# A hybrid trunk layer on one core: 16x16 diagonal blocks in the recurrence's inverse, jobs moved to VectorE, and spare TensorE products at three waits

## The chip, the core and the metric

The kernel runs on one core of a Trainium2 chip. The core has four engines with instruction streams of their own that this text speaks of: TensorE (PE in the rows; its weight loads are PEld), VectorE (DVE), ScalarE (ACT) and GpSimd (POOL). SyncE (SP) issues most of the DMAs. The metric is the device time of one execution in microseconds; of several runs the median is taken. Beside it stands one profiled execution, from which all rows come.

## The reference

One layer of a diffusion trunk, for 128 context tokens and 512 latent tokens with shared parameters, all in float32 with a model width of 2048: a modulation vector from the condition, a normalised input, one combined projection into neighbourhood attention, spatial gating and a two-directional recurrence, one output projection, and 16 experts of a gated feed-forward layer. The part that the change touches most is the recurrence, 16 heads of 64 in two directions:

```python
def step(S, xs):
    r_t, w_t, k_t, v_t, a_t, b_t = xs
    sa = jnp.einsum('bhvk,bhk->bhv', S, a_t)
    S = S * w_t[:, :, None, :] + sa[..., None] * b_t[:, :, None, :] + v_t[..., None] * k_t[:, :, None, :]
    return S, jnp.einsum('bhvk,bhk->bhv', S, r_t)
```

The kernel does it in chunks of 64 tokens. Within a chunk the removal term (a and b) asks for the inverse of a 64x64 triangular matrix for each head and chunk.

## The kernel before

The program runs in stages: modulation (to 102 us), projection (to 862), attention (to 976), recurrence (to 1470), then the output projection and the experts, whose weights are streamed for the rest of the time. Three places matter.

**Recurrence, `block_rwkv` (L1132).** A unit u is one head pair (two heads, 64 partitions each) in one direction; there are NU = 16 units, each with NCK = 10 chunks of CK = 64 tokens. The work of a unit is spread over several lines of a hand-written plan, `plan(u)` (L1152): line u holds, for unit u+1, the products w, a and s0 of the decay and rate (L1481), the scan and the exponents; for unit u the score jobs sc0 to sc4 and the token-order transposes bk and vt; for unit u-1 the inverse; and in its slots, filled by `spread_out` (L1179), the chunk-by-chunk stages pw, u and z of units u-2 and u-3. Every engine walks the same lines in order and takes the items that are its own; TensorE runs `run_job` and `stage` (L1458 is the line on which nearly all products are recorded), VectorE empties the banks and does turns, the scan and the paddings, GpSimd runs its own order, `for u in range(NU + 4)`.

The inverse goes so. When the five score jobs of a unit are emptied into sc by VectorE (L1681), SP writes the blocks out to scratch lb (L1295, two DMAs) and reads the 8x8 diagonal blocks of the matrices into blk, 16 partitions with 80 rows each (L1298). GpSimd solves them in place with 2 x (8 - 2) = 12 products and sums (`solve`, L1391 and L1393, then a memset of the diagonal, L1394). SP writes the result to scratch tb (L1303) and reads it into comp, 128 pieces of 320 bytes (L1305). `place` on GpSimd (L1404, one for each half of the chunks) puts the blocks onto the diagonal of tt. VectorE transposes tt into tm (turn0, turn1, L1673). Then three levels, 2, 3 and 4, double the block size each: TensorE multiplies (job x), VectorE empties into xm with a mask (L1688), TensorE multiplies (job d), VectorE adds into tt and transposes again (L1691, L1673), and the last level writes tw (L1696). Chunk stage u needs tw.

On GpSimd line u has: shift of unit u+1 (adds one to sg, L1346), place of u-1, front of u+1 (L1354 to L1364: hc, pq, qq, and kd in two operations, L1362 and L1364), the scaled r (L1368, which waits for ScalarE's exponent), solve of u, the spreading of u-1 (L1411), a decay product, and in odd lines the sum of two directions (L1417). The scan on VectorE (L1701) waits for shift. On SP, ahead of the blocks of each odd unit, stand ten loads for the next head pair (L1272 to L1279); the write of the blocks stands behind them in the queue.

**Projection, `block_projection`.** Each of 23 blocks of columns is made by products p1 to p7 of 16 matmuls (L732). In block 0 product p6 waits for sums that VectorE makes (L597 and L599).

**Attention and recurrence starts.** TensorE begins the attention by a wait for loads (`once`), the recurrence by a wait for loads (`once_in`, then the weights of the first units).

## Time and profile before

| | us |
| --- | --- |
| median of 3 runs | 2944.12 |
| lowest and highest | 2941.83, 2952.87 |
| the profiled execution, its own time | 2945.5 |
| its span (first to last instruction) | 2943.8 |
| TensorE busy in the span | 2691.4 (91%) |
| VectorE busy | 1306.2 (44%) |
| GpSimd busy | 485.5 (16%) |
| recurrence, 1046 to 1395 us: TensorE, VectorE, GpSimd busy of 349.0 | 331.2, 213.8, 223.9 |

The mean granted clock of TensorE over the whole span is 0.958 of full speed. A busy share over the whole span is a mean over stages with different limits, so the table gives the stretch of the recurrence apart. In a timeline row the first number is the start, the second how long the row's instructions took, "xN" how many instructions of one kind a row joins, and the bracket how long the engine was idle before and what ended that. TensorE's products are pipelined: the time of one job is read from its start to the next one's start.

### The profile page before, as it was taken

To read this page: it belongs to the slowest core of one execution; us is meant where nothing else is said; L and a number is where in the kernel's file an instruction comes from. 1 tells how busy PE (TensorE), PEld (TensorE's weight loads), DVE (VectorE), ACT (ScalarE), POOL (GpSimd) and SP (SyncE) were. 2 spreads that over 40 slices of the span, in tenths; PEclk is the share of its full clock that TensorE was granted. 3 is DMA by queue.
4 is the path that set the end of the run, shared out by engine and by line. 5 is a ranking of instruction groups with operands and counts; after the bars stand their busy time and mean duration, and the time that the engine had idled before them with its cause. 6 is when DMAs were issued, how large, how long until landed. Compare 5 with 4: busy or idle time off the path is not lost. (4 is left out here: it accounts for less than half of the span.)

```text
span 2943.8 us, 60987 instructions
## 1 busy us (share of the span) xinstructions
PE 2691.4 (91%) x26020; PEld 1538.1 (52%) x26020; DVE 1306.2 (44%) x2324; ACT 558.2 (19%) x1552; POOL 485.5 (16%) x654
## 2 busy tenths in 40 slices
PE   5699989999979599999889999999999999999996
PEld 1367767666657589998744444333333333333332
DVE  1667576676626466665323114422233232222333
ACT  2100011022005355555422111100000000000002
POOL 0104000000015466675131000000000000000000
PEclk8899999999989789999989999999999999999998
DMA  9567555544627312211098878899999999999999
GB/s 408 223 211 212 191 171 196 215 179 179 220 63 154 134 40 48 68 49 45 21 355 339 306 291 341 314 400 403 403 403 404 404 399 394 401 404 405 405 413 353
DMA packets 263749, 777.50 MB, mean 264 GB/s; under 512 B 99986, under 2 KB 161065, under 8 KB 195329
## 3 DMA queue, kind: packets, MB, share of 16 engines
q1 hardware_dynamic: 251216, 712.63, 64.2%
q0 software_dynamic: 11968, 61.92, 7.0%
q8 instruction: 152, 2.49, 0.3%
q14 instruction: 45, 0.36, 0.0%
q10 hardware_dynamic: 368, 0.10, 0.0%
HBM read 707.81 MB, written 66.77 MB: 263 GB/s over the span
## 5 line engine op out<-in xcount | busy, mean ns | idle before, releaser
L2276 PE MATMUL oe_ps<-experts_ring,tail_arena 128*32 128x512 f32 x4096 | 500.2, 603 | 43.2 <-DMA experts_ring<-in_w_up 43.1
L620 DVE SCALAR_TENSOR_TENSOR pj_macc<-pj_mring,head_cond_t,pj_macc 128x1024 f32<-128x1024 f32 x240 | 297.0, 1278 | 186.5 <-DMA pj_mring<-in_w_ada 186.5
L2276 PEld LDWEIGHTS oe_ps<-experts_ring,tail_arena 128*32 128x32 f32 x4096 | 150.7, 111 | 341.2 <-issue 340.1
L732 PE MATMUL pj_ps<-head_hT,head_ring_in 128*128 128x320 f32 x1104 | 312.1, 436 | 6.6 <-DVE head_hT L593 4.2
L2309 PE MATMUL oe_ps<-experts_ring,oe_hidt 128*32 128x512 f32 x2880 | 312.0, 592 | 0.0
L2284 PE MATMUL oe_ps<-experts_ring,tail_arena 128*32 128x512 f32 x2048 | 272.2, 598 | 0.0
L732 PEld LDWEIGHTS pj_ps<-head_hT,head_ring_in 128*128 128x128 f32 x1104 | 210.8, 191 | 96.0 <-DVE head_hT L593 6.6
L2648 DVE SCALAR_TENSOR_TENSOR oe_hid_s<-oe_hid_s,oe_gcol_s,oe_ps 128x512 f32<-128x512 f32 x16 | 12.0, 747 | 534.6 <-ACT oe_hid_s L2490 534.6
L2381 PE MATMUL oe_ps<-experts_ring,tail_arena 128*128 128x512 f32 x480 | 220.8, 609 | 17.4 <-DMA experts_ring<-in_w_out 12.9
L732 PE MATMUL pj_ps<-pj_t,pj_s 128*128 128x320 f32 x736 | 210.3, 439 | 7.0 <-DVE pj_t L599 7.0
L2309 PEld LDWEIGHTS oe_ps<-experts_ring,oe_hidt 128*32 128x32 f32 x2880 | 108.0, 110 | 201.0 <-issue 201.0
L2215 POOL DMA_INDIRECT scratch_ffn<-tail_arena,oe_tok x16 | 22.8, 1428 | 983.0 <-DVE tail_arena L2654 960.6
L732 PEld LDWEIGHTS pj_ps<-pj_t,pj_s 128*128 128x128 f32 x736 | 141.3, 193 | 72.8 <-issue 10.3
L2381 PEld LDWEIGHTS oe_ps<-experts_ring,tail_arena 128*128 128x128 f32 x480 | 91.8, 195 | 121.4 <-issue 112.1
L2284 PEld LDWEIGHTS oe_ps<-experts_ring,tail_arena 128*32 128x32 f32 x2048 | 76.9, 112 | 147.5 <-issue 147.5
L2559 DVE STREAM_TRANSPOSE tail_arena<-tail_arena 32x512 f32<-32x512 f32 x192 | 134.7, 702 | 24.4 <-DMA tail_arena<-scratch_h,oe_tok 17.9
L2490 ACT ACTIVATE oe_hid_s<-oe_ps 128x512 f32<-128x512 f32 x16 | 9.6, 597 | 675.2 <-PE oe_ps L2284 675.2
L496 POOL DMA_DIRECT2D scratch_z<-pj_stage x19 | 14.0, 736 | 689.8 <-DVE pj_stage L667 658.7
L571 ACT COPY pj_stage<-pj_ps 128x320 f32<-128x320 f32 x23 | 9.8, 425 | 602.7 <-PE pj_ps L732 602.7
L732 PE MATMUL pj_ps<-pj_t,head_ring_in 128*128 128x320 f32 x368 | 102.8, 432 | 0.0
L732 PE MATMUL pj_ps<-head_hT,pj_s 128*128 128x320 f32 x368 | 102.8, 432 | 0.0
L667 DVE TENSOR_TENSOR pj_stage<-pj_stage,pj_ps 128x320 f32<-128x320 f32 x161 | 75.5, 481 | 49.3 <-PE pj_ps L732 49.2
(414 smaller groups left out, 3952.7 us busy)
## 6 DMA issues: line engine op xcount, KB each, us to landing
experts_ring<-in_w_gate SPq DMA_DIRECT2D x128, 1024.0 KB, 23.9
experts_ring<-in_w_up SPq DMA_DIRECT2D x128, 1024.0 KB, 26.2
experts_ring<-in_w_down SPq DMA_DIRECT2D x128, 1024.0 KB, 22.6
experts_ring<-in_w_out SPq DMA_DIRECT2D x68, 1024.0 KB, 7.3
pj_mring<-in_w_ada SPq DMA_DIRECT2D x64, 1024.0 KB, 9.7
head_ring_in<-in_w_in SPq DMA_DIRECT2D x23, 2048.0 KB, 8.5
ada_ring<-in_w_ada SPq DMA_DIRECT2D x16, 2048.0 KB, 19.5
scratch_z<-pj_stage POOLq DMA_DIRECT2D x19, 640.0 KB, 8.0
```

Of the source, the lines that this page charges most:

```text
L496: pool.dma_start(z_d[ZROW[b]:ZROW[b] + 2].rearrange("g p t -> p g t"), stage[:, slot]).then_inc(out_sem[slot], 16)
L571: nc.scalar.copy(c_part(b, 0, 0), bank("p1", b)[:, 0:TH]).then_inc(p1c, 1)
L620: a = nc.vector.scalar_tensor_tensor(acc, w, scalar, acc, ALU.mult, ALU.add)
L667: nc.vector.tensor_tensor(dst, one, bank(name, b)[:, 0:TH], ALU.add).then_inc(done, 1)
L732: mm = pe.matmul(bank(name, b)[:, 0:TH], a[:, k, :], h[:, k, :], start=(k == 0), stop=(k == KH - 1))
L2215: pool.indirect_dma_start(out=ffn_rows, out_offset=bass.IndirectOffsetOnAxis(ap=tok[:, e:e + 1], axis=0), in_=y, in_offset=None, compute_o ...
L2276: pe.matmul(ps[32 * i:32 * i + 32, bank, :], xe[:, k, GROUPS[i % 2]], w[:, kk * DE + 512 * (i // 2):kk * DE + 512 * (i // 2) + 512], start ...
L2284: mm = pe.matmul(ps[32 * i:32 * i + 32, GB + 2, :], xe[:, k, GROUPS[2]], w[:, kk * DE + 512 * (i % 2):kk * DE + 512 * (i % 2) + 512], star ...
L2309: mm = pe.matmul(ps[32 * i:32 * i + 32, DB + c, :], hidt[:, k, rows], w[:, col * 512:(col + 1) * 512], start=start, stop=stop)
L2381: mm = pe.matmul(ps[:, banks(t) + h, :], rows, w[:, h * 512:(h + 1) * 512], start=(k == 0), stop=False)
L2559: tr = nc.vector.transpose(dst[32 * q:32 * q + 32, :, 32 * g:32 * g + 32], src[32 * g:32 * g + 32, :].rearrange("m (k p two) -> m k two p" ...
L2648: nc.vector.scalar_tensor_tensor(hid_s[:], hid_s[:], gcol_s[:], ps[:, GB + 1, :], ALU.mult, ALU.mult).then_inc(hid_done, 1)
```

## The change

**Blocks.** The solved diagonal blocks are 16x16 instead of 8x8. They lie on 80 partitions, one block each, instead of on 16; the solve has 2 x (16 - 2) = 28 operations of 14 to 56 elements a partition instead of 12 of 60 to 120. Level 2 goes, with its four jobs on TensorE, two emptyings, two additions and two transposes a unit; levels 3 and 4 stay. The block write has the same 1,280 rows of 256 bytes; the read into blk is 1,280 pieces of 64 bytes (32 before), the write to tb 80 rows of 1 KB (16 of 2,560 bytes), and the read into comp two DMAs of 640 pieces of 64 bytes (one of 128 of 320). The constants for level 3's mask go.

**Jobs moved to VectorE.** place (each half right before its turn), shift (right before the scan) and kd (in `removal`, before bb) leave GpSimd's order. SP's read into comp waits for the place of the unit before.

**Order.** In the plan turn0 goes from behind sc2 to behind sc3, turn1 from behind sc3 to behind sc4, and the jobs of the levels later.

**Spare products.** TensorE gets products whose results nobody reads: 12 of 320 columns between p1 and p6 of the projection's block 0; 16 of 256 columns ahead of the attention's first wait; in the recurrence 18 ahead of the first wait, 5 behind the first job a of unit 0 with index 1, 6 behind s0, 8 ahead of unit 0's first job x; and in the last line (u = NU + 2) one of 128 columns behind each stage u and z.

```diff
@@ block_projection, TensorE
                 if b == 0:
+                    for _ in range(12):
+                        pe.matmul(bank("p6", b)[:, 0:TH], a_part(b, 0, 0)[:, 0, :], b_part(0, 0)[:, 0, :], start=True, stop=True)
                     pe.wait_ge(t_ready, 2)
@@ block_attention, TensorE
+            for _ in range(16):
+                pe.matmul(Y[:, 0:2 * P], mask[:, 0, :], mask[:].rearrange("p d n -> p (d n)"), start=True, stop=True)
             pe.wait_ge(once, 16)
@@ block_rwkv
-    SB = 8
-    FIRST_LV, LAST_LV = 2, 4
+    SB = 16
+    NBK, STRIDE = 2 * NCK * CK // SB, SB * CK + SB
+    FIRST_LV, LAST_LV = 3, 4
...
-    MOVED, ZEROS = 5 * 16, NT * 16
+    MOVED, ZEROS = 6 * 16, NT * 16
...
-        blk, prod, comp = sb("blk", [2 * SB, 81 * SB]), sb("prod", [2 * SB, 12 * NCK]), sb("comp", [P, NCK, SB])
+        blk, prod, comp = sb("blk", [NBK, SB * SB + SB]), sb("prod", [NBK, SB * SB // 4]), sb("comp", [P, NCK, SB])
@@ SP
                 sp.wait_ge(moved, ZEROS + MOVED * u + 64)
-                sp.dma_start(comp[:].rearrange("p c k -> p (c k)"), tb_d.rearrange("g (i x) -> (g i) x", i=SB)).then_inc(moved, 16)
+                if u:
+                    sp.wait_ge(placed, 2 * u)
+                for h in range(2):
+                    src = tb_d[h * NBK // 2:(h + 1) * NBK // 2, :].rearrange("(c b) (i k) -> (b i) c k", c=NCK, k=SB)
+                    sp.dma_start(comp[HEADS[h]], src).then_inc(moved, 16)
@@ GpSimd, solve
-                    nc.gpsimd.tensor_tensor(part, t[:, rows, :, j:j + 1].to_broadcast(shape), t[:, j:j + 1, :, cols].to_broadcast(shape), ALU.mult).then_inc(tinit, 1)
+                    nc.gpsimd.tensor_tensor(part, t[:, rows, j:j + 1].to_broadcast(shape), t[:, j:j + 1, cols].to_broadcast(shape), ALU.mult).then_inc(tinit, 1)
@@ TensorE
+            spare_products(zo[:, 0], 18)
             pe.wait_ge(once_in, 4 * 16)
...
                 run_job(key)
-            for line in LINES:
+                spare_products(zo[:, 0], {"w": 0, "a": 5 * key[1], "s0": 6}[key[0]])
+            for u, line in enumerate(LINES):
+                if u == NU + 2:
+                    emptied(JOBS[-R:])
@@ VectorE
+            def place(v, b):
+
+                dve.wait_ge(moved, ZEROS + MOVED * (v + 1))
...
+                dve.wait_ge(act_ev, RANK[G["w", 1, v]])
+                nc.vector.tensor_scalar(sg[:], sg[:], 1.0, 1.0, ALU.add, ALU.mult).then_inc(shifted, 1)
                 dve.wait_ge(shifted, v + 1)
...
+                nc.vector.tensor_scalar(kd[:], ar[:], pp[:, 1:2], pp[:, 9:10], ALU.mult, ALU.add).then_inc(bk_done, 1)
+                dve.wait_ge(bk_done, 2 * v + 1)
+                nc.vector.tensor_tensor(kd[:], kd[:], kt[:], ALU.mult).then_inc(bk_done, 1)
                 nc.vector.scalar_tensor_tensor(bb[:], ar[:], 1.0, kk[:], ALU.add, ALU.mult).then_inc(cs_done, 1)
...
-                        dve.wait_ge(tinit, MADE + (STEPS + 3) * (u - 1) + STEPS + 1 + b + 1)
+                        place(u - 1, b)
+                        dve.wait_ge(placed, 2 * (u - 1) + b + 1)
                         turn(u - 1, b)
```

VectorE, one line of the steady recurrence from the scan to turn1, before (rw_cs is the scan's result, rw_sc the emptied scores, rw_st a chunk's state, rw_tm the turned tt):

```order
L1701 SCALAR_TENSOR_TENSOR rw_cs<-mixers_reset,rw_sg 128x640
L1681 TENSOR_TENSOR rw_sc<-rw_rot,mixers_mask 128x512 x2
L1744 SCALAR_TENSOR_TENSOR rw_st<-rw_zo,rw_ecp,rw_ste 128x64
L1681 TENSOR_TENSOR rw_sc<-rw_rot,mixers_mask 128x512
L1673 STREAM_TRANSPOSE rw_tm<-rw_tt 128x160
L1742 TENSOR_TENSOR rw_st<-rw_zo,rw_ecp 128x64
L1681 TENSOR_TENSOR rw_sc<-rw_rot,mixers_mask 128x512
L1673 STREAM_TRANSPOSE rw_tm<-rw_tt 128x160
L1688 TENSOR_TENSOR rw_xm<-rw_rot,mixers_kept 128x320
L1681 TENSOR_TENSOR rw_sc<-rw_rot,mixers_mask 128x512
```

The same line after the change (rw_sg<-rw_sg is the shift, rw_tt<-rw_comp the place):

```order
L1710 TENSOR_SCALAR rw_sg<-rw_sg 128x640
L1712 SCALAR_TENSOR_TENSOR rw_cs<-mixers_reset,rw_sg 128x640
L1690 TENSOR_TENSOR rw_sc<-rw_rot,mixers_mask 128x512 x2
L1759 SCALAR_TENSOR_TENSOR rw_st<-rw_zo,rw_ecp,rw_ste 128x64
L1690 TENSOR_TENSOR rw_sc<-rw_rot,mixers_mask 128x512
L1757 TENSOR_TENSOR rw_st<-rw_zo,rw_ecp 128x64
L1690 TENSOR_TENSOR rw_sc<-rw_rot,mixers_mask 128x512
L1678 TENSOR_TENSOR rw_tt<-rw_comp,mixers_kept 128x160
L1682 STREAM_TRANSPOSE rw_tm<-rw_tt 128x160
L1690 TENSOR_TENSOR rw_sc<-rw_rot,mixers_mask 128x512
L1678 TENSOR_TENSOR rw_tt<-rw_comp,mixers_kept 128x160
L1682 STREAM_TRANSPOSE rw_tm<-rw_tt 128x160
```

The first turn moves one score behind, the place stands ahead of it on the same engine, and the last score of the line stands behind both.

GpSimd between one unit's solve and the next, before (an odd line):

```order
L1394 MEMSET rw_blk 16x8x10
L1411 TENSOR_SCALAR rw_tw<-rw_tt,mixers_half 128x5x32 x2
L1375 TENSOR_TENSOR rw_ecp<-rw_ec 128x9
L1417 TENSOR_TENSOR rw_osum<-rw_of 128x640
L1346 TENSOR_SCALAR rw_sg<-rw_sg 128x640
L1404 TENSOR_TENSOR rw_tt<-rw_comp,mixers_kept 128x160 x2
L1354 TENSOR_TENSOR rw_hc<-rw_cs,mixers_halves 128x10
L1356 TENSOR_TENSOR rw_pq<-rw_cs,rw_hc 128x640
L1358 TENSOR_TENSOR rw_qq<-rw_pq,rw_sg 128x640
L1362 TENSOR_SCALAR rw_kd<-rw_ar,rw_pp 128x640
L1364 TENSOR_TENSOR rw_kd<-rw_kd,rw_kt 128x640
L1368 TENSOR_TENSOR rw_aq<-rw_rt,rw_e_in 128x10x64
```

After the change:

```order
L1396 MEMSET rw_blk 80x16
L1402 TENSOR_SCALAR rw_tw<-rw_tt,mixers_half 128x5x32 x2
L1377 TENSOR_TENSOR rw_ecp<-rw_ec 128x9
L1408 TENSOR_TENSOR rw_osum<-rw_of 128x640
L1360 TENSOR_TENSOR rw_hc<-rw_cs,mixers_halves 128x10
L1362 TENSOR_TENSOR rw_pq<-rw_cs,rw_hc 128x640
L1364 TENSOR_TENSOR rw_qq<-rw_pq,rw_sg 128x640
L1370 TENSOR_TENSOR rw_aq<-rw_rt,rw_e_in 128x10x64
```

Shift, the two places and the two operations of kd are gone from there.

## Rows read from the trace of the kernel before

**Rows 1.** Windows: length, then busy time and instructions of each engine, PEclk, DMA.
```profile
1046.00:1395.00 349.00, 331.20 (x9558) 315.56 (x9554) 213.84 (x488) 195.55 (x742) 223.85 (x328) 1.00 0.21 52
```

**Rows 2.** TensorE's timeline at a job of a level: start, length, line, operation.
```profile
1239.97 0.75 PE L1458 MATMUL rw_rot<-rw_tm,rw_near 64*64 64x32 f32 x20
1240.53 1.10 PE L1458 MATMUL rw_rot<-rw_aq,rw_bk 64*64 64x128 f32 x16
```

**Rows 3.** Timeline of SP's DMA issues, around units 2, 8 and 15.
```profile
1053.73 1.20 SPq L1295 DMA_DIRECT2D scratch_lb<-rw_sc  x2
...
1230.43 0.33 SPq L1303 DMA_DIRECT2D scratch_tb<-rw_blk  x1
1232.09 0.34 SPq L1305 DMA_DIRECT2D rw_comp<-scratch_tb  x1
...
1235.59 1.37 SPq L1279 DMA_DIRECT2D rw_sin<-in_state_wkv  x1
...
1238.15 0.59 SPq L1279 DMA_DIRECT2D rw_sin<-in_state_wkv  x1
...
1404.94 1.20 SPq L1295 DMA_DIRECT2D scratch_lb<-rw_sc  x2
...
1418.93 0.31 SPq L1303 DMA_DIRECT2D scratch_tb<-rw_blk  x1
1420.61 0.34 SPq L1305 DMA_DIRECT2D rw_comp<-scratch_tb  x1
```

**Rows 4.** GpSimd's timeline: kd at the start, units 8 and 15.
```profile
993.20 1.53 POOL L1364 TENSOR_TENSOR rw_kd<-rw_kd,rw_kt 128x640 f32<-128x640 f32 x1
...
1223.55 0.40 POOL L1391 TENSOR_TENSOR rw_prod<-rw_blk 16x60 f32<-16x60 f32 x1 [2.21 <-DMA rw_blk<-scratch_lb]
...
1234.15 2.19 POOL L1404 TENSOR_TENSOR rw_tt<-rw_comp,mixers_kept 128x160 f32<-128x160 f32 x2
...
1413.23 0.40 POOL L1391 TENSOR_TENSOR rw_prod<-rw_blk 16x60 f32<-16x60 f32 x1 [13.72 <-DMA rw_blk<-scratch_lb]
...
1416.13 0.43 POOL L1391 TENSOR_TENSOR rw_prod<-rw_blk 16x120 f32<-16x120 f32 x1
...
1418.06 0.29 POOL L1391 TENSOR_TENSOR rw_prod<-rw_blk 16x60 f32<-16x60 f32 x1
...
1422.37 1.00 POOL L1404 TENSOR_TENSOR rw_tt<-rw_comp,mixers_kept 128x160 f32<-128x160 f32 x2 [1.30 <-DMA rw_comp<-scratch_tb]
```

**Rows 5.** VectorE's timeline: the scan and last score of a line, unit 15's turn0.
```profile
1234.22 1.80 DVE L1701 TENSOR_TENSOR_SCAN rw_cs<-mixers_reset,rw_sg 128x640 f32<-128x640 f32 x1 [2.33 <-POOL rw_sg L1346]
...
1241.66 0.69 DVE L1681 TENSOR_TENSOR rw_sc<-rw_rot,mixers_mask 128x512 f32<-128x512 f32 x1 [0.41 <-PE rw_rot L1458]
...
1422.93 0.34 DVE L1673 STREAM_TRANSPOSE rw_tm<-rw_tt 128x160 f32<-128x160 f32 x1
```

**Rows 6.** DMA issues from 1000 to 1400 us: count, KB each, median us to landing.
```profile
rw_blk<-scratch_lb SPq DMA_DIRECT2D x15, 40.0 KB, 3.2
```

**Rows 7.** TensorE's timeline at the starts of projection, attention and recurrence.
```profile
122.60 7.21 PE L732 MATMUL pj_ps<-pj_t,pj_s 128*128 128x320 f32 x16 [6.97 <-DVE pj_t L599]
129.64 4.47 PE L732 MATMUL pj_ps<-head_hT,head_ring_in 128*128 128x320 f32 x16
...
873.40 0.48 PE L971 MATMUL at_ps<-at_ident,at_ck 128*128 128x128 f32 x1 [13.83 <-DMA at_ident<-scratch_ident]
...
983.09 2.43 PE L1481 MATMUL rw_rot<-rw_xwa,rw_wa 64*64 64x320 f32 x16 [12.13 <-DMA rw_sin<-in_state_wkv]
```

**Rows 8.** TensorE's timeline in the last line: first products of four chunks.
```profile
1454.91 0.33 PE L1458 MATMUL rw_zo<-rw_vtok,rw_bktok 64*64 64x64 f32 x4 [0.73 <-DVE rw_st L1744]
...
1457.72 0.33 PE L1458 MATMUL rw_zo<-rw_vtok,rw_bktok 64*64 64x64 f32 x4 [0.73 <-DVE rw_st L1744]
...
1464.41 0.48 PE L1458 MATMUL rw_zo<-rw_vtok,rw_bktok 64*64 64x64 f32 x4 [0.73 <-DVE rw_st L1744]
...
1468.05 0.48 PE L1458 MATMUL rw_zo<-rw_sc,rw_vtok 64*64 64x64 f32 x4 [0.73 <-DVE rw_st L1744]
```

More of the change, by code:

```diff
@@ L284, in recurrence_constants @@
             ch.link(nc.gpsimd.memset(half[rows, h:h + 1], 1.0 if h == g % 2 else 0.0))
[L285 to L287 removed]
+    for h in range(2):
+        ch.link(nc.gpsimd.tensor_scalar(kept[:, 4, h, :], join[:, 4, :], half[:, h:h + 1], None, ALU.mult))
     ch.link(nc.gpsimd.memset(kept[:, 5:7], 0.0))
@@ L1192, in timeline @@
     def timeline(u):
-        return spread_out(plan(u), both(chain(u - 3, BC, NCK), chain(u - 2, 0, BC)))
+        items = spread_out(plan(u), both(chain(u - 3, BC, NCK), chain(u - 2, 0, BC)))
+        if u == NU + 2:
+            return [i for item in items for i in ((item, "filler") if item[-1] in ("u", "z") else (item,))]
+        return items
     def decays_made(v):
@@ L1424, in _ @@
             for u in range(NU + 4):
-                if u + 1 < NU:
-                    shift(u + 1)
-                if 1 <= u <= NU:
-                    place(u - 1)
                 if u + 1 < NU:
@@ L1444, in _, with spare_products @@
         def _(pe):
+            def spare_products(bank, n, cols=2 * P):
+                for _ in range(n):
+                    pe.matmul(bank[:, 0:cols], mask[:, 0, :], mask[:].rearrange("p d n -> p (d n)")[:, 0:cols], start=True, stop=True)
+            spare_products(zo[:, 0], 18)
             pe.wait_ge(once_in, 4 * 16)
```

98 lines of the change are left out of this document (45 added, 53 removed).

## The prediction

> **What bounds the kernel now.** I read the windows of the stages first. The change touches the projection, the attention and the recurrence; what follows the recurrence is left as it is, so a microsecond saved ahead of it is a microsecond of the end. The recurrence from 1046 to 1395 us is TensorE's: it is busy 331.2 of 349.0 us at full clock, while VectorE, ScalarE and GpSimd are busy 196 to 224 us [rows 1]. One unit (a head pair in one direction) takes 27.0 us: the write of the score blocks is issued at 1053.73 for unit 2 and at 1404.94 for unit 15, and (1404.94 - 1053.73) / 13 = 27.02 [rows 3]. TensorE idles 17.8 us in 12.9 of them, 1.4 us each. Beside it runs a loop, and it is the thing to read: last score job emptied, two DMAs and a read back into blk, the solve on GpSimd, two DMAs into comp, place, turn0, and then the next unit's scores. In unit 15, where no other work disturbs it, write to solve takes 1413.23 - 1404.94 = 8.29, the solve 1418.93 - 1413.23 = 5.70, write of its result to read of it 1.68, and read to place 1.76 [rows 3, 4]. In the steady state the solve takes 1230.43 - 1223.55 = 6.88 [rows 3, 4]. The sum of the loop up to the place is thus 18.6 us, and the row of place says that it starts at 1234.15, 2.06 after comp's read was issued at 1232.09, while the next unit's last score is emptied only at 1241.66 + 0.69 [rows 3 to 5]. So before the loop has some microseconds to spare and TensorE sets the pace.
>
> **Steady recurrence, TensorE's side.** Level 2 goes: four jobs of 20 products a unit. One such job stands from 1239.97 to the next job's start at 1240.53, 0.56 us [rows 2]; four are 2.25 us, 36 us over sixteen units. If nothing else were late, the period would be 27.0 - 2.25 = 24.75, less a few tenths since the scan's wait for GpSimd (2.33 us in its row [rows 5]) also goes: 24.6.
>
> **Steady recurrence, the loop's side.** The solve has 28 small operations for 12, of 14 to 56 elements a partition (together 1,120) for 60 to 120. In the rows 60 elements took 0.29 and 120 took 0.43 [rows 4]: 0.0023 us an element and 0.15 to 0.17 fixed. 28 x 0.17 + 1,120 x 0.0023 = 7.3, with 27 gaps of about 0.07 (what unit 15's 5.70 us leave beside its 12 operations of 0.29 to 0.43 and a memset) and the memset: 9.6 us, 3.9 more than unit 15's 5.7. That the price holds for 80 partitions as for 16 no row shows; the bounds are 8.5 (all at the size of the smallest) and 11. The reading of comp goes from 128 pieces to 1,280 of 64 bytes in two DMAs. The nearest row is that of blk, 1,280 pieces, 3.2 us to landing [rows 6]; comp now has 1.76. I take 3.2, bounds 1.8 and 3.7 (a second issue on SP). Place goes to VectorE, before turn0: 0.4 (between turn0's 0.34 and half of the 1.00 for two on GpSimd), turn0 0.34, the last score 0.69 [rows 4, 5]: 1.43. Since the order now has the last score of a unit behind place0 and turn0 on VectorE, the loop closes there: 8.29 + S + 1.68 + 3.2 + 1.43 = 14.6 + S, where S is the solve beside other work. Steady units pay 6.88 - 5.70 = 1.18 for that today. VectorE's two passes of 640 columns that lie beside the solve keep their place before the end of a line, so I keep 1.2 though the solve is longer: S = 10.8 and a period of 25.4 us. Place, shift and kd on VectorE cost there about 0.8 + 0.6 + 1.4 (a bound of 3.1 by GpSimd's own prices, kd's product 1.53 among them [rows 4]); it loses two emptyings, two additions and two transposes of level 2, and is idle two fifths of the time, so they cost nothing beside the loop.
>
> **SP's queue.** Every second unit SP issues ten loads behind comp's read: 1232.09 to 1238.74, 6.65 us, of which one issue of 1.37 where its like took 0.59 is an outlier: 5.9 [rows 3]. A unit's next write is due 3.2 + 1.43 = 4.6 after comp's issue, and comp is now two issues (0.4 more): the write is 1.6 late in six of the fourteen periods. Today that queue has 3.6 us to spare (1238.74 against 1242.35). The mean period is 25.4 + 1.6 x 6/14 = 26.1, against 27.0: over 14 periods **-12.6 us**, with -33 (the period 24.6) and +15 (28.1, below) as bounds.
>
> **The start, the last units.** At the start of the recurrence TensorE waits 12.13 us for loads until 983.09 [rows 7]. GpSimd then has one unit's chain before it, and kd's two operations leave it, the product alone 1.53 [rows 4]: -2.4 with a bit over half as much for the other, less what 18 spare products (18 x 0.36 = 6.5 at the slow price, in that wait) may overrun it, 0 to 2.5. Unit 0's loop is not hidden: the solve's 3.9 and comp's 1.4 come on top, less the step from GpSimd to VectorE: together **+1**. In the last line the same 5.3 is paid for unit 15, whose turn0 is at 1422.93 [rows 5]; against it one level of three leaves a chain of jobs that wait for each other, at least its 2.25 of TensorE, at most twice that: -3.3. The fillers of the last line fit in its waits, 0.73 a chunk and more [rows 8]; a chunk takes 1457.72 - 1454.91 = 2.81 early in that line and 1468.05 - 1464.41 = 3.64 late in it, its products 0.48 for four instead of 0.33, the same step as in the projection's two prices [rows 8]. If the fillers keep that step away, three chunks, -2.5. Together **-0.5**.
>
> **The spare products elsewhere.** Projection: TensorE waits 6.97 us and then does 16 products in 7.21, where the next 16 take 4.47 [rows 7]. Twelve spare products (24 instructions, at most 24 x 7.21/16 = 10.8 at the slow price, 6.7 at the other) go into the wait. If the products are at the faster price at its end: **-2.7**; if not, 0, or the overrun of 3.8 against it. Attention: TensorE waits 13.83 us for a DMA until 873.40 [rows 7]. Sixteen spare products of 256 columns at the projection's slow price are 16 x 7.21/16 x 256/320 = 5.8 us, which the wait holds if they start at its beginning; they start behind the engine's change of stage, for which no row stands, and may outlast it by half, 2.9. What a warmer start gives back no row here prices; it is taken as at most the projection's 2.7. **-0.7**, between -2.7 and +2.9. The Trainium skill ("TensorE: Matmul & The Clock Gate", Part 1) tells of a cold level of 1.2 GHz and a warm one of 2.4; the two prices of 16 products here, 7.21 and 4.47, agree with a step between levels, and by it these 2.7 us would be the whole gain of that wait; nothing of the sum needs it.
>
> **Sum.** -12.6 + 1 - 0.5 - 2.7 - 0.7 = -15.5 against the profiled execution's 2945.5 (its span of 2943.8 and 1.7 around it): 2930. That execution is 1.4 us over the median of 2944.12, so I say **2929**. A measurement of this kernel tells about 0.5%, 15 us, from no change.
>
> **Rivals.** *TensorE keeps the pace.* If GpSimd's small operations cost less than my line (S near 9.5) and the queue's loads are done in time, the period is 24.6 and the whole -33 + 1 - 0.5 - 3.4: 2909. For it: 1.4 us of waits a unit remain even in 24.75, and the loop has slack today. Against it: 14.6 + 9.6 alone is 24.2.
> *The solve is stretched.* GpSimd's operations beside VectorE's wide passes take longer: two place operations took 2.19 beside the scan (which itself took 1.80) and 1.00 alone [rows 4, 5]. A solve of 9.6 instead of 5.7 lies beside the scan, too, and the shift, both now on VectorE: S = 9.6 + 1.2 x 9.6/5.7 + 1.2 = 12.8; period 27.4, 28.1 with SP's delay, over 14 periods +15, with the other terms +12: **2957, slower**. It decides from S = 11.7, where the period is 27.0 again. The Trainium skill ("GPSIMD Engine Reference", 1. Specifications) says that GpSimd's SBUF interface is shared with VectorE and contended by VectorE's instructions with two SBUF inputs; the pair of rows just named agrees, and by that rule place and kd's product on VectorE would be such instructions: it speaks for this rival.
> *The two sides cancel.* S near 11.5 and the spare products gain nothing: 2944, no change.
> *The change doesn't do what it says:* the clock stays at half through all three waits: the first sum without 2.7, 0.7 and 2.5: 2935.
>
> **Chances and range.** Forecast 0.43 (2918 to 2938, two thirds of it faster by over 0.5%); TensorE's pace 0.2; cancelled or clock unmoved 0.2; stretched solve 0.17. Faster by over 0.5%: 0.43 x 0.65 + 0.2 = 0.48; slower by over 0.5%: two thirds of the stretched solve, and what no case holds, 0.18; the rest, 0.34, within. The range leaves out the far half of both outer rivals: 2903 to 2957.
>
> **What the next profile shows.** The solve: 28 operations in 10 to 11 us; comp's read to place in 3.2; the period of the block writes alternating near 25.4 and 27; VectorE waiting at place for comp; TensorE's share of 1046 to 1395 falling though its work is less. If place never waits, the first rival is right; if the solve is over 11.7, the second. Projection's first 16 products after the wait at 4.4 instead of 7.2. What would make all of it wrong: an engine that this loop doesn't name (ScalarE's exponents behind GpSimd's later passes) closing the circle.

## The result

The changed kernel takes 2967.95 us (median of 6 runs, 2963.23 to 2979.29) against 2945.26 for the kernel before: a ratio of 1.0072, with a 95% interval of 1.0056 to 1.0089. It is slower by about 21 us where 16 less were forecast, and it ends above the range. The profiled execution took 2968.51 us (span 2966.5, mean granted clock 0.956 against 0.958).

Where the span's 22.7 us came from, by the starts of the stages in the two traces (the ends of banks and the first products of stages). The first five stretches add up to the output projection's first product, 1483.42 before, 1509.22 after; the last goes to the end of the span:

| stretch | before | after | change | predicted |
| --- | --- | --- | --- | --- |
| to the projection's last product | 859.58 | 860.79 | +1.2 | -2.7 |
| from there to the attention's last product | 111.38 | 114.76 | +3.4 | -0.7 |
| from there to the emptying of unit 1's last score | 56.15 | 61.06 | +4.9 | +1 |
| 14 periods of the recurrence | 377.8 | 391.7 | +13.9 | -12.6 |
| from unit 15's last score to the output projection | 78.50 | 80.91 | +2.4 | -0.5 |
| the streamed rest | 1460.4 | 1457.3 | -3.1 | 0 |

The windows of the steady recurrence, after, answer to [rows 1]. The columns are the stretch, its length, busy time and instructions of PE, PEld, DVE, ACT and POOL, granted clock, DMA share and GB/s. The second row is a stretch inside unit 5; the third and fourth go from the last score of unit 6 to that of unit 7, and from unit 9's to unit 10's:

```profile
1046.00:1395.00 349.00, 307.50 (x8050) 287.29 (x8050) 210.13 (x451) 185.40 (x704) 201.08 (x469) 0.94 0.23 53
1170.40:1173.80 3.40, 3.40 (x53) 3.40 (x50) 1.63 (x4) 0.85 (x5) 3.05 (x4) 0.50 0.34 43
1176.89:1202.83 25.94, 24.50 (x696) 22.96 (x692) 16.86 (x39) 15.61 (x60) 14.48 (x36) 1.00 0.30 75
1258.64:1289.66 31.02, 25.95 (x656) 24.50 (x652) 18.16 (x37) 14.80 (x58) 16.62 (x37) 0.89 0.25 61
```

TensorE's busy time fell from 331.2 to 307.5 of 349 us; its idle time rose from 17.8 to 41.5, and its clock, 1.00 before, now drops within the stretch. A unit takes longer than before: the block writes of units 2 and 15 are (1428.33 - 1065.77) / 13 = 27.9 apart, against 27.02 [rows 3]. SP's issues, after:

```profile
1065.77 1.28 SPq L1301 DMA_DIRECT2D scratch_lb<-rw_sc  x2
...
1140.15 1.29 SPq L1315 DMA_DIRECT2D rw_comp<-scratch_tb  x2
...
1147.31 1.37 SPq L1284 DMA_DIRECT2D rw_sin<-in_state_wkv  x1
1148.77 1.31 SPq L1301 DMA_DIRECT2D scratch_lb<-rw_sc  x2
...
1169.77 1.94 SPq L1315 DMA_DIRECT2D rw_comp<-scratch_tb  x2
...
1428.33 1.28 SPq L1301 DMA_DIRECT2D scratch_lb<-rw_sc  x2
...
1443.85 0.32 SPq L1309 DMA_DIRECT2D scratch_tb<-rw_blk  x1
```

The ten loads behind comp's issue at 1140.15 hold the queue until 1148.68; the write of unit 5, whose last score was emptied at 1147.19, is issued at 1148.77, 1.6 late, as reckoned. GpSimd's solve (to set beside [rows 4]; units 5 and 15):

```profile
1155.93 0.46 POOL L1393 TENSOR_TENSOR rw_prod<-rw_blk 80x14 f32<-80x14 f32 x1 [2.36 <-DMA rw_blk<-scratch_lb]
...
1157.71 0.25 POOL L1395 TENSOR_TENSOR rw_blk<-rw_blk,rw_prod 80x36 f32<-80x36 f32 x1
1158.05 0.81 POOL L1393 TENSOR_TENSOR rw_prod<-rw_blk 80x44 f32<-80x44 f32 x1
...
1165.43 1.39 POOL L1395 TENSOR_TENSOR rw_blk<-rw_blk,rw_prod 80x36 f32<-80x36 f32 x1
...
1168.04 0.77 POOL L1402 TENSOR_SCALAR rw_tw<-rw_tt,mixers_half 128x160 f32<-128x160 f32 x2
...
1434.36 0.21 POOL L1393 TENSOR_TENSOR rw_prod<-rw_blk 80x14 f32<-80x14 f32 x1 [12.84 <-DMA rw_blk<-scratch_lb]
```

Unit 15's solve, in which no operation is lengthened, takes from 1434.36 to the write of its result at 1443.85, 9.5 us. Unit 5's takes 12.1, and only then GpSimd spreads level 3's result into tw (L1402, with the wait for it on TensorE's line L1450). What that does to unit 5, on TensorE and then VectorE ([rows 2, 5] before):

```profile
1168.96 0.33 PE L1450 MATMUL rw_wu<-rw_wsb,rw_tw 64*64 64x64 f32 x4 [2.84 <-POOL rw_tw L1402]
1169.20 1.09 PE L1450 MATMUL rw_rot<-rw_aq,rw_bk 64*64 64x128 f32 x16
1170.33 1.90 PE L1450 MATMUL rw_rot<-rw_aq,rw_bk 64*64 64x128 f32 x16
```
```profile
1165.28 1.49 DVE L1712 TENSOR_TENSOR_SCAN rw_cs<-mixers_reset,rw_sg 128x640 f32<-128x640 f32 x1
...
1174.74 0.69 DVE L1690 TENSOR_TENSOR rw_sc<-rw_rot,mixers_mask 128x512 f32<-128x512 f32 x1 [1.65 <-PE rw_rot L1450]
1175.34 0.32 DVE L1678 TENSOR_TENSOR rw_tt<-rw_comp,mixers_kept 128x160 f32<-128x160 f32 x1
...
1176.19 0.69 DVE L1690 TENSOR_TENSOR rw_sc<-rw_rot,mixers_mask 128x512 f32<-128x512 f32 x1 [0.15 <-PE rw_rot L1450]
```

TensorE waits 2.84 us for the spreading, the next score jobs run late and one at half clock (1.90 instead of 1.09), and VectorE, which has place behind sc3 in its order, reaches it at 1175.34, 5.57 after comp's read was issued. It does not wait there: comp had landed at 1173.39. So the solve delays the next unit a second time in this unit, through the spreading behind it. Four of the 14 periods have such a wait.

Four others have a longer one, which starts at SP's loads: VectorE's kd reads what they bring, and behind kd stands xm, for which TensorE waits. Between units 9 and 10, on VectorE and then TensorE:

```profile
1262.74 0.61 DVE L1718 TENSOR_SCALAR rw_kd<-rw_ar,rw_pp 128x640 f32<-128x640 f32 x1 [3.14 <-issue]
```
```profile
1266.74 1.28 PE L1450 MATMUL rw_rot<-rw_tt,rw_xm 64*64 64x32 f32 x20 [3.71 <-DVE rw_xm L1697]
```

"issue" is what the view writes where it finds no releaser; kd starts within 0.1 us of the landing of kk, the last of the four loads that it needs, here and in the other six units that have loads. The 14 periods, from last score to last score:

| from unit to unit | us each | TensorE in them |
| --- | --- | --- |
| 4-5, 6-7, 8-9, 12-13 | 25.9 to 26.4 | no wait over 0.6; idle 1.4 to 1.7, clock 1.00 |
| 2-3, 5-6, 7-8, 10-11 | 27.4 to 29.7 | waits 1.5 to 2.8 for the spreading |
| 1-2, 9-10, 11-12, 13-14 | 27.8 to 32.0 | waits 1.3 to 4.6 for xm behind kd |
| 3-4, 14-15 | 27.9, 25.2 | waits up to 1.2, none of these two |

Measured from the mean of the first group, 26.1, the second is 10 us longer in all and the third 15, with the stretches at half clock that lie in them. In none of the units 1 to 14 does place wait for comp: comp lands 0.1 to 4.3 us before place starts, and what VectorE waits for just before it is TensorE's score job. So it is not the forecast's loop, closed at place, that sets the pace after, but TensorE's order, with waits that the prediction's loop did not name.

The terms of the forecast's loop, each a mean over units 1 to 14 of the trace (for "predicted" the terms of the text; the mean period of 14 is their sum):

| | write late | write to solve | solve | to comp's issue | comp's issue to place | place to next last score | sum |
| --- | --- | --- | --- | --- | --- | --- | --- |
| before | 0.07 | 8.09 | 6.85 | 1.81 | 2.27 | 7.90 | 27.0 |
| predicted | 0.69 | 8.29 | 10.8 | 1.68 | 3.2 | 1.43 | 26.1 |
| after | 0.97 | 6.74 | 11.49 | 1.90 | 5.35 | 1.52 | 28.0 |

The groups of waits from 1072 to 1430 us (who waits, for whom: us in all, times, longest) name the same two, and besides chunk jobs that wait for small ScalarE copies (the copy into wsb: 3.6 us, 10 times, 0.4):

```profile
PE rw_wu L1450 <- POOL rw_tw L1402: 9.3, 4, 2.8
PE rw_rot L1450 <- DVE rw_xm L1697: 8.9, 4, 3.7
...
DVE rw_kd L1718 <- issue: 8.0, 5, 3.2
```

The starts ([rows 7] before), after:

```profile
122.92 4.57 PE L729 MATMUL pj_ps<-pj_t,pj_s 128*128 128x320 f32 x16
127.33 4.47 PE L729 MATMUL pj_ps<-head_hT,head_ring_in 128*128 128x320 f32 x16
...
868.02 9.82 PE L1019 MATMUL at_ps<-mixers_mask 128*128 128x256 f32 x32 [7.23 <-PEq L351]
877.68 0.27 PE L970 MATMUL at_ps<-at_ident,at_ck 128*128 128x128 f32 x1
...
980.51 10.76 PE L1434 MATMUL rw_zo<-mixers_mask 128*128 128x256 f32 x36 [4.97 <-PEq L839]
991.20 1.32 PE L1473 MATMUL rw_rot<-rw_xwa,rw_wa 64*64 64x320 f32 x16
```

The projection's row of 16 takes 4.57 instead of 7.21; the granted clock from 122.90 to 127.30 is 1.00, where from 122.60 to 129.60 it had been 0.62. In front of the attention and the recurrence the spare products come 7.23 and 4.97 us into the idle time (the change of stage), take 9.82 and 10.76, and end behind the moment at which the waits ended before.

### The profile page after: what moved, and what is told of

The parts are those of the page before. It is cut to its first block and busy times, and to the rows that moved or that the text cites. A ratio compares the mean times of both kernels' runs of the same rounds, so it can differ in the third digit from the quotient of the medians.

```text
span 2966.5 us, 58891 instructions
## 1 busy us (share of the span) xinstructions
PE 2714.0 (91%) x24890; PEld 1544.6 (52%) x24890; DVE 1315.0 (44%) x2308; ACT 555.3 (19%) x1552; POOL 457.3 (15%) x819
## 5 line engine op out<-in xcount | busy, mean ns | idle before, releaser
L2397 PE MATMUL oe_ps<-experts_ring,tail_arena 128*128 128x512 f32 x480 | 218.7, 604 | 15.5 <-DMA experts_ring<-in_w_out 12.2
## 6 DMA issues: line engine op xcount, KB each, us to landing
experts_ring<-in_w_up SPq DMA_DIRECT2D x128, 1024.0 KB, 25.9
```

Source lines behind the costliest of these rows:

```text
L2397: mm = pe.matmul(ps[:, banks(t) + h, :], rows, w[:, h * 512:(h + 1) * 512], start=(k == 0), stop=False)
```

## The experiments

All kernels compute the whole result. Ratios are to the kernel before, timed beside them. The period is the mean of the 14 from unit 1's last score to unit 15's in the one profiled execution, whose own time stands beside it, since single executions of one kernel differ by up to some 20 us. The periods differ between executions, too: e16 leaves the recurrence of the kernel before as it is, and has 26.4 for its 27.0, 8 us over 14 periods. A difference of half a microsecond between two periods thus shows nothing by itself. Two kernels whose intervals overlap are not told apart by the times alone.

| kernel | median | ratio (95%) | profiled | period |
| --- | --- | --- | --- | --- |
| before | 2945.26 | 1 | 2945.5 | 27.0 |
| after | 2967.95 | 1.0072 (1.0056 to 1.0089) | 2968.5 | 28.0 |
| e1_no_spare | 2972.67 | 1.0074 (1.0051 to 1.0097) | 2976.7 | 28.25 |
| e2_spread_first | 2996.48 | 1.0152 (1.0121 to 1.0183) | 3002.8 | 29.8 |
| e3_loads_early | 2962.97 | 1.0053 (1.0036 to 1.0070) | 2961.2 | 27.6 |
| e4_spread_loads | 2973.20 | 1.0078 (1.0051 to 1.0105) | 2973.2 | 28.0 |
| e5_spread_dve | 2963.53 | 1.0057 (1.0039 to 1.0076) | 2965.9 | 27.7 |
| e6_spread_dve_loads | 2960.65 | 1.0054 (1.0037 to 1.0072) | 2954.7 | 27.2 |
| e7_best | 2955.49 | 1.0035 (1.0021 to 1.0049) | 2954.2 | 27.4 |
| e8_before_dve_jobs | 2957.56 | 1.0039 (1.0022 to 1.0056) | 2963.1 | 27.8 |
| e9_pool_jobs | 2974.59 | 1.0091 (1.0060 to 1.0122) | 2976.2 | 28.6 |
| e10_weights_early | 2960.38 | 1.0042 (1.0025 to 1.0060) | 2968.8 | 27.9 |
| e11_weights_no_spare | 2962.22 | 1.0054 (1.0023 to 1.0085) | 2956.1 | 27.3 |
| e12_kd_pool | 2959.64 | 1.0037 (1.0018 to 1.0056) | 2955.1 | 27.0 |
| e13_two_buffers | 2952.07 | 1.0024 (1.0007 to 1.0041) | 2948.9 | 26.7 |
| e14_two_buffers_kd | 2953.30 | 1.0032 (1.0015 to 1.0050) | 2960.3 | 27.4 |
| e15_only_two_buffers | 2957.30 | 1.0050 (1.0032 to 1.0067) | 2944.5 | 27.0 |
| e16_before_projection | 2940.58 | 0.9981 (0.9968 to 0.9995) | 2941.4 | 26.4 |

### The spare products taken out

```diff
-                    for _ in range(12):
-                        pe.matmul(bank("p6", b)[:, 0:TH], ...)
...
-            spare_products(zo[:, 0], 18)
```

> The changed kernel (2967.95 us median) without any of the spare products of the three stages. Theory: the attention's 16 products are 32 instructions that took 9.82 us in a wait that held them only in part, and the recurrence's 18 took 10.76 us; attention and recurrence start about 7 and 3 us late by them, the projection gains 2.3, so without them the kernel is 5 to 8 us faster, near 2961, and the period of the units stays 28.0. Rival: what they give back by the clock in the attention, in the first unit and in the last line is worth more than their overrun; then this kernel is 3 to 8 us slower, near 2973.

2972.67, a ratio like that of after: all spare products together gain and cost nothing that can be told. The parts do differ. From the projection's end to the attention's last product takes 109.8, where after takes 114.8, and the recurrence's first product comes 12.3 us after that instead of 15.7 (before: 111.4 and 12.1). TensorE, e1:

```profile
985.50 1.89 PE L1466 MATMUL rw_rot<-rw_xwa,rw_wa 64*64 64x320 f32 x12 [12.27 <-DMA rw_sin<-in_state_wkv]
...
1484.87 0.48 PE L1443 MATMUL rw_zo<-rw_vtok,rw_bktok 64*64 64x64 f32 x4 [0.73 <-DVE rw_st L1747]
...
1488.51 0.48 PE L1443 MATMUL rw_zo<-rw_vtok,rw_bktok 64*64 64x64 f32 x4 [0.73 <-DVE rw_st L1747]
```

The last two rows are the last line, where e1's chunk takes 3.64 at half clock. After has fillers there, and they did not keep the clock; a chunk late in its last line takes 3.98:

```profile
1485.51 0.48 PE L1450 MATMUL rw_zo<-rw_vtok,rw_bktok 64*64 64x64 f32 x4
...
1488.69 0.79 PE L1434 MATMUL rw_rot<-mixers_mask 128*128 128x128 f32 x2
1489.49 0.48 PE L1450 MATMUL rw_zo<-rw_vtok,rw_bktok 64*64 64x64 f32 x4
```

### The spreading and the loads

**e2**: GpSimd spreads the unit before, then solves.

```diff
-                if u < NU:
-                    solve(u)
                 if 1 <= u <= NU:
                     for b in range(2):
                         spread_own(u - 1, b)
+                if u < NU:
+                    solve(u)
```

> The changed kernel with GpSimd's two spreading operations of the unit before put ahead of the solve instead of behind it; nothing else. Theory: TensorE's first stage u of a unit waits for them, 2.84 us behind the end of the long solve in the row read, and the clock falls in that wait; this closes a loop of 28.0 us. Without it the loop runs through the comp read, near 25.8, and the kernel gains 20 to 30 us: 2938 to 2948. Rival (the one that the prediction named): the solve, stretched by VectorE's passes, closes the loop through comp and place in any case; then the period stays over 27.3 and the gain is under 10 us: over 2958.

2996.48: slower than after by 0.8% of the time before. The delay only changes its place: GpSimd now waits for level 3, and the solve stands behind that wait (3.22 us of it just ahead of one solve, at 1162.37). e2's waits from 1072 to 1430:

```profile
POOL rw_tw L1402 <- DVE rw_tt L1700: 40.7, 17, 4.1
```

**e3**: the loads go to the even unit, ahead of its result's write, so that no block write stands behind them. **e4** is e2 and e3 together.

```diff
-                if u % 2 and q + 1 < NPAIR:
-                    sp.wait_ge(bk_done, 2 * u + 2)
+                blocks_out(u)
+                if u % 2 == 0 and q + 1 < NPAIR:
+                    sp.wait_ge(bk_done, 2 * u + 4)
...
-                blocks_out(u)
```

> The changed kernel with SP's ten loads of the next pair put ahead of the write of the solve's result (while the solve runs) instead of behind the read of comp; nothing else. Theory of the queue: the block writes of the odd units are 1.0 to 3.8 us late by these loads (seven units), so this gains 7 x 1.9 = 13 us at most: 2955 to 2961. Rival: the write's lateness is hidden since the loop is closed elsewhere, or the loads now delay the solve's result instead; then 2965 to 2971.

> Both moves of e2 and e3. If the spreading closes the loop and the queue delays the odd units, the period is 25.0 and the kernel is at 2925 to 2935, under the kernel before. If only the spreading matters it is where e2 is; if the stretched solve holds, over 2950.

e3's writes come on time, but in the even units 4 to 12 the loads now stand before the result's write, and solve to comp's issue rises to 5 to 6.7 us; the median is 5 us under after's, with overlapping intervals. e4's period is after's again.

**e5**: the spreading runs on VectorE, right behind level 3's turn. **e6**: e5 with e3's loads. **e7**: e6 without the spare products of the attention and the recurrence.

```diff
+                    if lv == LAST_LV - 1:
+                        nc.vector.tensor_scalar(chunks(tw[:, u % NS, :, HB * d:HB * d + HB], b), chunks(tt, b), half[:, d:d + 1], 1.0, ALU.mult, ALU.mult).then_inc(owned, 1)
```

> The changed kernel with the two spreading operations of a unit moved from GpSimd, behind the solve, to VectorE, right behind the turn of level 3; nothing else. Theory: the changed kernel's loop is closed by GpSimd's order; behind the solve TensorE waits for the spreading, and ahead of the solve (e2) the solve waits for level 3, so only off that engine is it free. Then the loop runs through comp: 7 from the write to the solve, 11.8 for it, 1.7, 3.1 and 1.3, near 25.2, over 26 with the loads on SP: 15 to 28 us faster than the changed kernel, 2940 to 2953. Rival: the solve, stretched to 11 to 12.5 us by VectorE's passes, with SP's loads holds the period over 27.3 whatever else is moved; then over 2958.

> e5 with SP's loads of the next pair ahead of the write of the solve's result, as in e3. Theory: with the spreading off GpSimd the odd units' late writes are what is left; the period falls to 25.2 for all units: 2928 to 2940, at or under the kernel before. Rival: as e5 (the loads are hidden): 2940 to 2953, or over 2958 where the stretched solve holds.

> e6 without the spare products of the attention and of the recurrence (those of the projection stay). Theory: attention and recurrence start 2 to 4 us late each by them and get about as much back by the clock, so it is within 5 us of e6. Rival: they cost 8 us in all: 2920 to 2932; or they save 5.

e5 takes the comp-to-place term from 5.35 to 4.52, a period of 27.7; e3, which leaves the spreading where it was, takes it to 4.44, so that term does not tell the two delays apart. By the medians e5 gains 4 us, with overlapping intervals. e6 adds little; e7, at 1.0035, is faster than after by more than both intervals, and slower than before.

### The jobs on VectorE apart from the blocks

**e8** is the kernel before, 8x8 blocks and all, with place, shift and kd on VectorE. **e9** is after with the three on GpSimd again.

```diff
-            def shift(v):
-                pool.wait_ge(act_ev, RANK[G["w", 1, v]])
-                nc.gpsimd.tensor_scalar(sg[:], sg[:], 1.0, 1.0, ALU.add, ALU.mult).then_inc(shifted, 1)
...
+                dve.wait_ge(act_ev, RANK[G["w", 1, v]])
+                nc.vector.tensor_scalar(sg[:], sg[:], 1.0, 1.0, ALU.add, ALU.mult).then_inc(shifted, 1)
```

> The kernel before (8x8 blocks, three levels, no spare products) with only place, shift and kd moved to VectorE. If these jobs on VectorE stretch the solve or hold up VectorE, this is slower than before by 5 us or more; if, as the period of 27.0 says, TensorE sets the pace there, it is within 5 us of before, and the whole loss of the change belongs to the 16x16 blocks and the order around them.

> The changed kernel with shift, place and kd back on GpSimd in the order of the kernel before; 16x16 blocks, two levels, the order of turns and the spare products stay. e8 showed that these jobs on VectorE cost about 10 us with 8x8 blocks. If the two parts of the change add, this is 10 us under the changed kernel, near 2958. Theory: they don't; behind a solve of 11 us GpSimd's own order (solve, spreading, shift, place after comp, front, kd, scaled r, next solve) sums to over 28 us, so this is 10 us or more slower, over 2978: the jobs had to leave GpSimd for these blocks, and VectorE was no free place.

e8: the jobs alone cost 0.39%, 11 us, where the prediction priced them at nothing. Windows of 1072 to 1395, before and then e8:

```profile
1072.00:1395.00 323.00, 306.27 (x8882) 292.05 (x8878) 196.36 (x452) 182.34 (x697) 207.07 (x302) 1.00 0.22 54
```
```profile
1072.00:1395.00 323.00, 299.72 (x8551) 282.55 (x8548) 230.04 (x495) 173.72 (x666) 136.30 (x229) 1.00 0.21 53
```

VectorE's busy time rises by 33.7 us in this window. The waits of TensorE for st, the chunk's state on VectorE, before and then e8:

```profile
PE rw_zo L1458 <- DVE rw_st L1744: 4.6, 8, 0.6
```
```profile
PE rw_zo L1436 <- DVE rw_st L1736: 9.1, 11, 1.1
```

TensorE, which sets the pace there, is idle 23.3 instead of 16.7. This row accounts for 4.5 of the 6.6 more; the rest is spread over smaller groups. What stands ahead of st in ten of these eleven waits is the first half of place. One of them on GpSimd, VectorE and TensorE:

```profile
1157.94 1.54 POOL L1356 TENSOR_TENSOR rw_qq<-rw_pq,rw_sg 128x640 f32<-128x640 f32 x1
```
```profile
1158.41 1.25 DVE L1657 TENSOR_TENSOR rw_tt<-rw_comp,mixers_kept 128x160 f32<-128x160 f32 x1
...
1160.66 0.31 DVE L1657 TENSOR_TENSOR rw_tt<-rw_comp,mixers_kept 128x160 f32<-128x160 f32 x1
```
```profile
1160.53 0.42 PE L1436 MATMUL rw_zo<-rw_vtok,rw_bktok 64*64 64x64 f32 x3 [0.85 <-DVE rw_st L1736]
```

Beside GpSimd's product of 640 columns the first half of place takes 1.25 and ends 0.2 behind it; the second half, alone, takes 0.31. VectorE's idle share, the cover that the prediction named, says nothing of this. In the changed kernel both halves take 0.32, so e8's way of losing 11 us is not that kernel's, and no run shows what the jobs cost with 16x16 blocks apart from the loads. e9 shows the other half: with GpSimd's jobs back, 16x16 blocks cost 27 us. On GpSimd shift then stands behind the solve, the spreading and a sum of the line before, and the scan waits for it, and st behind the scan: TensorE's longest group of waits in e9 is for st, 24.9 us from 1072 to 1430. e9, VectorE:

```profile
1168.01 1.49 DVE L1726 TENSOR_TENSOR_SCAN rw_cs<-mixers_reset,rw_sg 128x640 f32<-128x640 f32 x1 [5.81 <-POOL rw_sg L1356]
```

So each half of the change costs by itself: the jobs alone, with 8x8 blocks, +11, the blocks (with the order and the spare products) +27, all +21. By the medians the jobs' move pays back 6 of the blocks' price; the intervals of e9 and after overlap.

### VectorE's wait for the loads

**e10** is e5 with the six weight loads of ten issued early, **e11** e10 without the spare products of the attention and the recurrence, **e12** e11 with kd on GpSimd.

```diff
+                if u % 2 == 0 and q + 2 < NPAIR:
+                    sp.wait_ge(act_ev, RANK[G["s0", 0, u + 1]])
+                    load_w(q + 2)
...
-                nc.vector.tensor_tensor(kd[:], kd[:], kt[:], ALU.mult).then_inc(bk_done, 1)
+                nc.gpsimd.tensor_tensor(kd[:], kd[:], kt[:], ALU.mult).then_inc(bk_done, 1)
```

> e5 (spreading on VectorE) with only the six weight loads of SP's ten put ahead of the write of the solve's result; the four that depend on the end of a line stay behind the read of comp. Theory: e6 moved the lateness from the odd units' block write to the even units' result write (1.7 to 4 to 6 us); with the loads split neither is late, the odd period falls by 2.5 us: 12 to 18 us under e5, 2946 to 2951. Rival: VectorE's load (kd, place and shift added) holds the period over 27; then within 5 us of e5, 2959 to 2966.

> e10 without the spare products of attention and recurrence. As e7 against e6 (5 us faster in the median): 3 to 7 us under e10. Rival: equal.

> e11 with kd's two operations back on GpSimd, ahead of its wait for ScalarE's exponent (7 us a unit in the changed kernel), the other moved jobs on VectorE. Theory: VectorE loses 1.4 us a unit of work that stands between the last score and the levels, GpSimd has the time: 8 to 15 us under e11, near the kernel before or under it. Rival: kd's operations beside VectorE's make both longer, or kd then comes late for the paddings: no change or slower.

None is told from e5 or from another. The four loads that stay still come late: e10's kd on VectorE waits for them, and with kd on GpSimd (e12) the next reader, bb, takes over that wait. Waits of 1072 to 1395, e10 and then e12:

```profile
DVE rw_kd L1712 <- issue: 10.2, 4, 3.2
```
```profile
DVE rw_bb L1708 <- DMA rw_kk<-scratch_kk: 11.1, 6, 3.6
```

**e15** is after with two buffers each for kt, rt, vt and kk, so that all ten loads can be issued during the even unit's solve, some 15 us earlier (for unit 4's, 5.6 us behind its block write instead of 20.6). **e13** adds e5's spreading, **e14** is e12 with the two buffers.

```diff
-        rt, kt, vt, kk = sb("rt", [P, T]), sb("kt", [P, T]), sb("vt", [P, T]), sb("kk", [P, T])
+        rt, kt, vt, kk = (sb(n, [P, 2, T]) for n in ("rt", "kt", "vt", "kk"))
...
-                if u % 2 and q + 1 < NPAIR:
-                    sp.wait_ge(bk_done, 2 * u + 2)
+                blocks_out(u)
+                if u % 2 == 0 and q + 1 < NPAIR:
+                    if u:
+                        sp.wait_ge(bk_done, 2 * u)
...
-                blocks_out(u)
```

> The changed kernel with two buffers each for the four loads of a pair, so that all ten loads of the next pair are issued while the solve of the even unit runs and wait for nothing; nothing else. Theory: the loads hold up the odd units' block writes and VectorE's kd: 10 to 15 us under the changed kernel, 2953 to 2958. Rival: the spreading behind the solve holds the period in any case: 2962 to 2968.

> e5 (spreading on VectorE) with the two buffers of e15. Theory: neither GpSimd's order nor the loads close a loop now; what is left is the chain of write, solve and read, 7 + 11.5 + 1.7 + 3.1 + 1.3 = 24.6, and TensorE's line of 25.9; period 26, 25 to 30 us under the changed kernel, 2938 to 2945. Rival: VectorE's jobs hold it at 27: 2952 to 2960.

> e13 with kd on GpSimd and without the spare products of attention and recurrence (e12 with two buffers). Theory: as e13 or a few us under it: 2933 to 2943, under the kernel before. Rival: as e12, 2952 to 2960.

e15's writes are 0.03 late instead of 0.97. Its median is 7 us under after's by the ratios, with overlapping intervals, and its profiled execution is 13 under its own median, so its period of 27.0 flatters it. e13, both repairs, is 1.0024: faster than after by more than both intervals, about two thirds of the loss back, and still not as fast as before. So the two delays together are shown to cost about 14 us; neither repair alone is told from after. e14 does not differ from it: with the loads in time it does not matter which engine has kd. e13, windows of 1046 to 1395:

```profile
1046.00:1395.00 349.00, 312.94 (x8485) 291.96 (x8479) 224.32 (x499) 191.90 (x741) 190.13 (x450) 0.98 0.24 56
```

TensorE is still idle 36 us in a stretch that held 13 units, and its clock still not full. In e13's waits from 1072 to 1395 what is left is small and scattered; the second row is TensorE waiting for the turn behind place, and place now waits for comp, as forecast, in 5 of the 14 units:

```profile
PE rw_zo L1443 <- DVE rw_st L1754: 8.3, 9, 1.5
...
PE rw_rot L1443 <- DVE rw_tm L1675: 6.7, 4, 2.1
...
PE rw_wu L1443 <- ACT rw_wsb L1621: 4.2, 12, 0.4
```

### The projection's spare products on the kernel before

```diff
                 if b == 0:
+                    for _ in range(12):
+                        pe.matmul(bank("p6", b)[:, 0:TH], a_part(b, 0, 0)[:, 0, :], b_part(0, 0)[:, 0, :], start=True, stop=True)
                     pe.wait_ge(t_ready, 2)
```

> The kernel before with only the projection's 12 spare products. Theory: the 16 products behind the wait take 4.5 us instead of 7.2 and the time falls by 2 to 3 us, under what three rounds tell apart from no change (0.5%). Rival: the gain is lost again at the next wait for DMA: 0.

2940.58 against 2945.0: 0.9981, 0.9968 to 0.9995, and with that the fastest kernel of the study, though by little. In its one trace the recurrence, in which nothing is changed, is 8 us shorter than before's, so what the edit gains is read from the medians and from the rows here. The spare products and p6 on TensorE:

```profile
116.27 6.62 PE L806 MATMUL pj_ps<-head_hT,head_ring_in 128*128 128x320 f32 x24
122.91 4.57 PE L732 MATMUL pj_ps<-pj_t,pj_s 128*128 128x320 f32 x16
```

## Why the prediction was wrong

**The bound: the step that failed.** TensorE before: right. After, the prediction put the pace on a loop that closes at place, with VectorE waiting there for comp. Place waits for comp in none of the units 1 to 14. The pace stayed with TensorE's order, at 26.1 us where nothing long is waited for, and two waits that the forecast had at nothing lengthen eight of the 14 periods: the spreading behind the solve (10 us in all) and xm behind kd behind SP's loads (15 us). The mean period was 28.0 for 26.1, which is 26.5 of the 38 us between the forecast sum (-15.5) and the trace's +22.7. That 26.1 is also the forecast's mean is chance: it was the mean of 25.4 and 27 there.

**Comp's issue to place, 3.2 forecast, 5.35 measured: the largest term that was mis-sized.** It was priced as a DMA's landing, and the landing came out at 3.5 in the mean (3.46 in unit 15, undisturbed). The other 1.8 is VectorE, late because TensorE's score job is late. What makes TensorE late differs from unit to unit: the spreading in four, the loads in four, in the others only its own work and short waits. A longer instruction sequence on an engine delays all that is queued behind it; the text asked that of SP and not of GpSimd, and of SP only for the block write. Moving the spreading ahead (e2) makes it worse; moving it to VectorE (e5) and moving the loads (e15) gain little alone and 14 us together (e13).

**TensorE's 24.6.** In the undisturbed periods TensorE is busy 24.5 and idle 1.4 to 1.7, where the prediction had some 23.4 and 1.4 (its 24.75 less the 1.4): its busy time fell by 1.1 a unit from before's 25.6 (331.2 us in 12.9 units), and not by the 2.25 of level 2's jobs. Why the other jobs took about 1 us more is open.

**The solve, 10.8 forecast, 11.5 measured.** Its price by elements held for 80 partitions: 9.5 undisturbed for 9.6 forecast, and the smallest operation 0.21 for 0.20. The share of other work was 2.0 instead of 1.2: the operation of 36 elements takes 0.25 alone and 1.39 beside the scan. That is rare, five operations in the 16 solves; 41 others take 0.5 to 0.6 more beside VectorE's three passes of 640 columns that make bk and aq (in the row at 1158.05, 0.81 for 44 elements, 0.27 alone). The forecast had counted two such passes. The Trainium skill ("GPSIMD Engine Reference", 1. Specifications) says that GpSimd's SBUF interface is shared with VectorE, whose instructions with two SBUF inputs contend for it; the rows of 0.25 and 1.39 agree with it.

**Write to solve, 8.29 forecast, 6.74 measured.** Taken from unit 15 of before; the new one has 6.0 there. A gain of 1.5 not foreseen.

**VectorE's jobs at no cost: not shown, and with 8x8 blocks wrong.** The 2.8 us a unit were sized right: in after place takes 0.6, shift 0.6 and kd 1.5. Before's blocks with the same jobs lose 11 us (e8), through place beside a GpSimd product. In the changed kernel the cost that the traces show is kd's wait, next.

**SP's loads.** The delay of 1.6 in unit 5 is the forecast's number; over the units it is 0.97 for 0.69. Missed was that VectorE now reads what they load: kd's wait, 8.0 us in five units of the window, and TensorE's wait for xm behind it. Both are gone with the two buffers (e15, e13).

**Rivals.** *The stretched solve* (2957, a period of 28.1) is nearest in time and period, but not by its mechanism: the solve is at 11.5, under its 11.7, and most of the time was lost elsewhere. *TensorE's pace* came true by its sign, place never waits, but not by its time: TensorE's order sets the pace, at 26.1 and more and not at 24.6. The sign asked only which of two limits holds and left no room for TensorE waiting on a third. *The two sides cancel* had the solve near 11.5 and spare products that gain nothing; both came true (e1 for the second), and yet the time was 24 us over its 2944. *Clock unmoved*: at the projection it moved; in the recurrence it fell below before's.

**The start and end, +1 and -0.5 forecast, +4.9 and +2.4 measured.** Of the start, 4.5 is the first period, 24.2 for 19.7 us: unit 0's loop in full. (Unit 1's write comes 2.7 late behind the loads, which the sum had only for later units; that counts in the 14 periods.) In the last line the fillers did not hold the clock and made a chunk longer, 3.98 for 3.64.

**Spare products.** The projection's -2.7 holds where it acts: the products behind p6 start 2.3 us earlier than in the trace of before, and on its own (e16) the edit gains 4.4 us by the medians, 1.5 to 9.4 by the interval. (That stretch's end still moved by +1.2: the projection's end varies between executions, 863.4 in e1 and 855.9 in e16.) The attention's -0.7 came out at +3.4, in part by a slip in its own step: 16 products were priced as 16 instructions, though the sentence before it had counted twelve products as 24. With 32 they are 11.5 at the slow price, and 9.82 measured. The recurrence's 18 products have the same slip: 6.5 forecast for 18, and 10.76 measured for 36 instructions. Its bound of 2.5 for an overrun was passed, too: 15.7 for 12.1 from the attention's last product; most of it is given back by unit 0's last score, +0.5 in all.

**What stays open.** e13 is still 7 us over before, and 23 over the forecast's 2929. Its period, 26.7, is 2.1 over the forecast's 24.6. The rows of waits suggest that level 2's jobs had covered waits of chunk stages for VectorE and for small ScalarE copies, so that taking them away gives idle time and not a shorter unit; no run isolates that, and the clock's drop to 0.98 is part of the same stretch.

## What to carry to other kernels

When an operation on a side engine gets longer, go through all that is queued behind it on that engine and ask who waits for each, before pricing it as one term of one loop. When an operation moves to another engine, ask too when its inputs arrive: here kd brought a wait for loads into VectorE's order. An engine's idle share is no cover for a job moved to it: what counts is what runs beside the job there, and whether another engine waits for what then stands behind it. Spare products belong where a wait is longer than they are, counted from the moment at which the engine can begin them, and one such place (here the projection) was worth more than all of them.
